# Two heads per attention step: a 1024-column exponential and product in place of two of 512 columns

### Which function is being tuned?

```python
SEQ, DEPTH, HEAD_DIM = 2048, 2, 64
DILATED_PATTERNS = ((128, 1), (512, 4), (2048, 16))   # (window, dilation)
WINDOW_B = 128

def banded_attention(q, k, v, bias, half, blk, sink=None):
    # (N, L, H, hd); query i sees the keys with |key - query| <= half
    ...
    s = jnp.einsum('nbqkgd,nbjkd->nbkgqj', qb, kw).astype(jnp.float32) * (hd ** -0.5)
    s = s + bias.reshape(Hk, G, blk, 3 * blk).astype(jnp.float32)[None, None]
    ...
    pr = jnp.exp(s - m[..., None])
    den = jnp.sum(pr, axis=-1)
    ...
    pr = (pr / den[..., None]).astype(v.dtype)
    o = jnp.einsum('nbkgqj,nbjkd->nbqkgd', pr, vw).reshape(N, Lp, Hq, hd)[:, :L]
...
def dilated_mixer(q, k, v, biases):            # branch A: 8 heads, 3 patterns
    for (w, d), bias in zip(DILATED_PATTERNS, biases):
        half = w // (2 * d)
        # positions are regrouped by residue mod d, then banded attention
        o, lse = banded_attention(to_sub(q), to_sub(k), to_sub(v), bias, half, half)
    ...                                        # patterns combined by their softmax denominators
# per layer:
qa, ka = rmsnorm(qa, qnorm_a_g[l]), rmsnorm(ka, knorm_a_g[l])    # per head of 64
ya = dilated_mixer(qa, ka, va, biases_a)
qb, kb = rmsnorm(qb, qnorm_b_g[l]), rmsnorm(kb, knorm_b_g[l])
yb, _ = banded_attention(qb, kb, vb, bias_b, WINDOW_B, WINDOW_B, sink=sink_b[l])   # branch B: 8 query heads, 2 key heads
```

### What was edited?

A step now serves two heads. Both heads' keys lie in one buffer without zeros, head 0 on partitions 0 to 63 and head 1 on 64 to 127, and each score matmul reads 64 rows. The two heads' scores go to banks 0 and 1, which are one PSUM tile of 1024 columns; one exponential and one product with Ebuf take all 1024 columns. P has three slots of 1024 columns. A group of steps takes both sums banks (2 and 3), one for each head. The steps of branch A come in another order: for each residue mod 4, one step of the pattern with dilation 16 and two of the pattern with dilation 4 go into one group of sums; then come two steps of dilation 1 for each quarter of the sequence. The values are loaded by residue in the same manner. There are 80 steps of branch A and 46 of branch B in each layer, and the product with the values runs two steps behind the scores. The dense work of a step is doubled, and normalisation by the denominators is queued 1 and 2 steps after a group instead of 3, 4 and 6. VectorE writes the normalised keys of both heads with one instruction instead of two, and GpSimd clears less memory. The core of the diff:

```diff
...
-        psb = [stack.enter_context(nc.psum_tensor(f"ps{i}", [128, 512], F32)) for i in range(8)]
+        pss = stack.enter_context(nc.psum_tensor("pss", [128, 1024], F32))
+        psb = [pss[:, 0:512], pss[:, 512:1024]] + [stack.enter_context(nc.psum_tensor(f"ps{i}", [128, 512], F32)) for i in range(2, 8)]
...
-        kbuf = [[Xb(b, u * 5120, 5120, BF16) for u in range(2)] for b in range(2)]
+        kbuf = [Xb(b, 0, 5120, BF16) for b in range(2)]
...
-        kb = [Gv(27136 + u * 4096, 4096, BF16) for u in range(2)]
+        kb = Gv(27136, 4096, BF16)
...
-        P = [YP[:, 8192 + i * 512:8192 + (i + 1) * 512] for i in range(6)]
+        P = [YP[:, 8192 + i * 1024:8192 + (i + 1) * 1024] for i in range(3)]
...
-        fills = collections.Counter()
+        bank_gate = [None] * 8
 
         def bank8():
             return rot("bank8", range(8))
 
         def take(b, sums=False):
 
-
-            fills[b] += 1
-            f = fills[b]
-            return dict(b=b, gate=(f"free{b}", f - 1) if f > 1 else None, full=None if sums else tick(f"full{b}"), free=(f"free{b}", f))
+            gate = bank_gate[b]
+            bank_gate[b] = tick(f"free{b}")
+            return dict(b=b, gate=gate, full=None if sums else tick(f"full{b}"), free=bank_gate[b])
+
+        def take_scores():
+
+            gates = bank_gate[0:2]
+            full, free = tick("full1"), tick("free1")
+            bank_gate[0] = bank_gate[1] = free
+            return dict(gates=gates, full=full, free=free)
...
-            dst = [(rows, kbuf[b][u][rows, 256 + n * 512:256 + (n + 1) * 512], False) for u, rows in ((0, U0), (1, U1))]
+            dst = [(ALLP, kbuf[b][:, 256 + n * 512:256 + (n + 1) * 512], False)]
...
-        pv_of_slot = [None] * 6
+        pv_of_slot = [None] * 3
 
         def run_steps(steps, fill, look):
+
             n = len(steps)
             for i in range(n + look):
                 if i < n:
                     st = steps[i]
                     if st.get("pre"):
                         st["pre"]()
-                    st["bank"] = take(rot("S", SB))
-                    st["ps"] = rot("P", range(6))
+                    st["bank"] = take_scores()
+                    st["ps"] = rot("P", range(3))
                     st["p_gate"] = pv_of_slot[st["ps"]]
                     st["pm"] = tick("pm")
                     put("front", st=st)
                     now[0] = i
-                    if late and late[0][0] <= i:
+                    while late and late[0][0] <= i:
                         late.popleft()[1]()
                     fill.run(st["fill"])
                 if i >= look:
                     g = st["group"]
                     first = "bank" not in g
                     if first:
-                        g["bank"] = take(rot("O", OB), True)
-                    st["pv_at"] = tick("pv")
+                        g["bank"] = [take(2, True), take(3, True)]
+                    st["pv_at"] = tick("pv", 2)
                     pv_of_slot[st["ps"]] = st["pv_at"]
-                    put("back", st=st, first=first, vt=[[vt_at[name] for name in pv[4]] for pv in st["pv"]])
+                    put("back", st=st, first=first, vt=[[vt_at[name] for name in pv[3]] for pv in st["pv"]])
                     if st["last"]:
-                        g["sums"] = st["pv_at"]
+                        g["sums"] = [("pv", st["pv_at"][1] - 1), st["pv_at"]]
                         g["post"](g)
...
+            qv, kk = qv_[buf], kbuf[buf]
+
+            def q_of(off, dims):
+                return [ap(qv[rows, :], off, dims) for rows in HALF]
+
+            def k_of(off, step):
+                return [ap(kk[rows, :], off, [[step, 128]]) for rows in HALF]
+
+            def v_of(t):
+                return [vt[:, t, 128:256], vt[:, t, 0:128]]
+
+            for r4 in range(4):
+                g = {}
+                qk, pv = [], []
+                for i in range(4):
+                    r = r4 + 4 * i
+                    c0 = i * 128
+                    qk.append((k_of(256 + r, 16), q_of(32 * r, [[512, 4], [1, 32]]), c0, c0 + 128))
+                    pv.append((v_of(37 + r), (c0, c0 + 128), lambda b, c0=c0: b[:, c0:c0 + 128], [f"vt3{r4}"]))
+                steps.append(dict(qk=qk, pv=pv, ev=(4, 128, e_rep(2 * c, 512, 128, 4)), e=2, group=g, last=False))
...
+                steps.append(dict(qk=[(k2(4), q2(3, 1), 0, 128), (k2(0), q2(0, 1), 128, 256), (k2(1), q2(0, 2), 256, 512)],
+                                  pv=[(v2(4), (0, 128), o2(3, 1), names), (v2(0), (128, 256), o2(0, 1), names), (v2(1), (256, 512), o2(0, 2), names)],
+                                  ev=(2, 256, e_rep(2 * c, 256, 256, 2)), e=1, group=g, last=False))
+                steps.append(dict(qk=[(k2(2), q2(1, 2), 0, 256), (k2(3), q2(2, 2), 256, 512)],
+                                  pv=[(v2(2), (0, 256), o2(1, 2), names), (v2(3), (256, 512), o2(2, 2), names)],
+                                  ev=(2, 256, e_rep(2 * c, 256, 256, 2)), e=1, group=g, last=True))
+
+                def post(g, r4=r4):
+                    if r4 == 0:
+                        late_flush()
+                    for u in range(2):
+                        put("sum3", g=g, u=u, r4=r4, place=region_at[2], y=("ya", total["ya"]) if total["ya"] else None)
+                        acc_at[u] = g["bank"][u]["free"]
+                    fin_hook(("r", r4), g["sums"][1])
...
+                a = 4 * Q
+                steps.append(dict(qk=[(k1(a + 4), q1(3, 1), 0, 128), (k1(a), q1(0, 1), 128, 256), (k1(a + 1), q1(0, 2), 256, 512)],
+                                  pv=[(v1(a + 4), (0, 128), o1(3, 1), vn(a + 4)), (v1(a), (128, 256), o1(0, 1), vn(a)),
+                                      (v1(a + 1), (256, 512), o1(0, 2), vn(a + 1))],
+                                  ev=(2, 256, e_rep(2 * c, 0, 256, 2)), e=0, group=g, last=False))
+                steps.append(dict(qk=[(k1(a + 2), q1(1, 2), 0, 256), (k1(a + 3), q1(2, 2), 256, 512)],
+                                  pv=[(v1(a + 2), (0, 256), o1(1, 2), vn(a + 2)), (v1(a + 3), (256, 512), o1(2, 2), vn(a + 3))],
+                                  ev=(2, 256, e_rep(2 * c, 0, 256, 2)), e=0, group=g, last=True))
...
+                    late_add(1, logs)
+                    late_add(2, inv)
+                    late_add(2, fin)
...
+                for kt in kts:
+                    sh = 128 * (1 - (kt - b))
+                    ev = Ebuf[:, 0:8, 640 + sh:640 + sh + 128]
+                    st = dict(qk=[([kb[rows, kt * 128:(kt + 1) * 128] for rows in HALF], [qb_blk(rows, b) for rows in HALF], 0, 512)],
+                              pv=[([vb[:, kt, 0:128], vb[:, kt, 64:192]], (0, 512), lambda bk: bk[:, :], [])],
+                              ev=(8, 128, ev), e=3, group=g, last=(kt == kts[-1]), b=b, kt=kt)
...
-                    st["fill"] = (tot - 4.0) / 35.0 if c == 0 else tot / 37.0
+                    st["fill"] = (tot - 4.0) / 18.0 if c == 0 else tot / 18.5
...
-            run_steps(steps, fill, 3)
+            run_steps(steps, fill, 2)
...
                     bank = st["bank"]
-                    if new(bank["gate"]):
-                        e.wait_ge(*at(bank["gate"]))
+                    for tok in bank["gates"]:
+                        if new(tok):
+                            e.wait_ge(*at(tok))
                     for lhsT, rhs, c0, c1 in st["qk"]:
-                        mm = e.matmul(psb[bank["b"]][:, c0:c1], lhsT=lhsT, rhs=rhs, start=True, stop=True)
+                        for u in range(2):
+                            mm = e.matmul(psb[u][:, c0:c1], lhsT=lhsT[u], rhs=rhs[u], start=True, stop=True)
                     mm.then_inc(sem[bank["full"][0]], 1)
                 elif kind == "back":
                     st = it["st"]
                     bank = st["group"]["bank"]
-                    if it["first"] and new(bank["gate"]):
-                        e.wait_ge(*at(bank["gate"]))
                     if new(st["pm"]):
                         e.wait_ge(*at(st["pm"]))
                     if "pair" in st and new(clr_vt[st["pair"][0]]):
                         e.wait_ge(*at(clr_vt[st["pair"][0]]))
                     if "branch_b" in st and new(vb_done[st["branch_b"]][st["kt"] // 4]):
                         e.wait_ge(*at(vb_done[st["branch_b"]][st["kt"] // 4]))
-                    for j, (lhsT, c0, c1, oap, _) in enumerate(st["pv"]):
-                        for tok in it["vt"][j]:
-                            if new(tok):
-                                e.wait_ge(*at(tok))
-                        end = j == len(st["pv"]) - 1
-                        mm = e.matmul(oap(psb[bank["b"]][:, :]), lhsT=lhsT, rhs=P[st["ps"]][:, c0:c1], start=(it["first"] and j == 0),
-                                      stop=(st["last"] and end), skip_group_check=True)
-                    mm.then_inc(sem["pv"], 1)
+                    for u in range(2):
+                        if it["first"] and new(bank[u]["gate"]):
```

(82 more changed lines are left out.)

177 lines of the change are left out of this document (61 added, 116 removed).

### What did one profiled run look like?

The page is one execution under the profiler, slowest core; times in us unless marked ns, Lnnn a source line. Parts: engine busy times, 40 slices in busy tenths (PEclk is TensorE's granted clock), DMA queues, the critical chain, the costliest instruction groups (busy, mean ns, idle before and its releaser), DMA issues.

```text
span 2286.7 us, 34182 instructions; the slowest of 8 cores (2281.0 to 2286.7 us)
## 1 busy us (share of the span) xinstructions
PE 2099.0 (92%) x11296; PEld 1028.3 (45%) x11296; DVE 1175.2 (51%) x1931; ACT 946.8 (41%) x1527; POOL 186.7 (8%) x201
## 2 busy tenths in 40 slices
PE   5887878899999999999988887798999999999998
PEld 1555533344444444444446555243444444444443
DVE  3788876565421221125856887765555112211276
ACT  4677886544321001113656778844443110011132
POOL 4110000010100000000130100000001000000000
PEclk8999999999999999999999999999999999999999
DMA  8641432455735303531253413413746532052113
GB/s 228 106 61 27 57 93 34 60 71 98 109 37 79 37 1 39 78 37 28 97 102 74 52 29 49 111 20 56 129 56 93 75 41 37 1 76 41 21 34 139
DMA packets 233795, 149.27 MB, mean 65 GB/s; under 512 B 87515, under 2 KB 211579, under 8 KB 233595
## 3 DMA queue, kind: packets, MB, share of 16 engines
q0 software_dynamic: 152240, 85.01, 29.5%
q1 hardware_dynamic: 81388, 62.08, 9.3%
HBM read 211.07 MB, written 21.00 MB: 101 GB/s over the span
## 4 chain that ended last, share of the span: by engine, by line
PE 79%; ACT 8%; issue 6%; DVE 5%; DMA 1%; ACTq 0%; DVEq 0%; SPq 0%
PE ps L1219 27%; PE ps L1124 14%; PE ps L1232 13%; PE ps L1194 5%; PE ps L1205 4%; PE ps L1244 4%; PE ps L1183 3%; PE ps L1165 3%; ACT YP L1320 2%; PE ps L1135 2%; ACT G L1327 2%; PE ps L1114 1%; DVE YP L1453 1%; PE ps L1253 1%; PE ps L1145 1%
## 5 line engine op out<-in xcount | busy, mean ns | idle before, releaser
L1219 PE MATMUL ps<-hT,ring 128*128 128x512 bf16 x2816 | 608.8, 379 | 0.0
L1124 PE MATMUL ps<-hT,ring 128*128 128x512 bf16 x1856 | 490.3, 389 | 26.2 <-ACT scr L1338 13.2
L1219 PEld LDWEIGHTS ps<-hT,ring 128*128 128x128 bf16 x2816 | 275.3, 98 | 332.5
L1320 ACT ACTIVATE YP<-ps 128x512 bf16<-128x512 f32 x504 | 290.7, 591 | 187.8 <-PE ps L1165 182.5
L1346 ACT ACTIVATE scr<-ps 128x512 f32<-128x512 f32 x176 | 95.5, 595 | 629.9 <-PE ps L1219 629.8
L1509 DVE TENSOR_TENSOR G<-ps,scr 128x512 bf16<-128x512 f32 x176 | 113.3, 686 | 465.6 <-PE ps L1219 465.6
L1232 PE MATMUL ps<-G,YP 128*128 128x512 bf16 x1408 | 305.2, 379 | 0.0
L1124 PEld LDWEIGHTS ps<-hT,ring 128*128 128x128 bf16 x1856 | 179.7, 100 | 198.7 <-issue 44.5
L1183 PE MATMUL ps<-YP,G 128*128 128x128 bf16 (+2 forms) x1272 | 201.8, 260 | 66.2 <-DVE X L1439 27.6
L1430 DVE TENSOR_TENSOR YP<-YP,Ebuf 128x512 bf16<-128x512 bf16 x504 | 202.6, 421 | 103.6 <-ACT YP L1320 100.3
L1232 PEld LDWEIGHTS ps<-G,YP 128*128 128x128 bf16 x1408 | 137.6, 98 | 166.3
(11 more groups left out here) (89 smaller groups left out, 1853.1 us busy)
## 6 DMA issues: line engine op xcount, KB each, us to landing
ring<-w_in POOLq DMA_DIRECT2D x42, 512.0 KB, 9.3
X<-x SPq DMA_DIRECT2D x16, 1024.0 KB, 18.6
YP<-w_ffn_down POOLq DMA_DIRECT2D x8, 1408.0 KB, 18.5
ring<-w_ffn_gate POOLq DMA_DIRECT2D x20, 512.0 KB, 8.5
ring<-w_ffn_up POOLq DMA_DIRECT2D x20, 512.0 KB, 10.2
ring<-w_out POOLq DMA_DIRECT2D x8, 1024.0 KB, 10.7
xscr<-X SPq DMA_DIRECT2D x8, 1024.0 KB, 4.2
X<-xscr SPq DMA_DIRECT2D x8, 1024.0 KB, 14.5
```

What stands on the lines that cost most here:

```text
L1124: mm = e.matmul(psb[bank["b"]][:, :], lhsT=it["lhsT"], rhs=it["rhs"], start=(k == 0), stop=(k == 7))
L1219: mm = e.matmul(psb[bank["b"]][:, :], lhsT=it["W"][:, wi, k, it["mi"] * 128:(it["mi"] + 1) * 128], rhs=hc(k, n), start=(k == 0), stop=(k = ...
L1320: e.activation(out=P[st["ps"]], in_=psb[bank["b"]][:, :], func=AF.Exp).then_inc(sem[bank["free"][0]], 1)
```

### How fast was the old version?

| | before |
|---|---|
| time, median of 3 runs | 2289.53 us |
| span of the profiled execution, slowest core | 2286.7 us |
| spans of the 8 cores | 2281.0 to 2286.7 us |
| TensorE matmuls, busy | 2099.0 us (92%) |
| VectorE, busy | 1175.2 us (51%) |
| ScalarE, busy | 946.8 us (41%) |
| GpSimd, busy | 186.7 us (8%) |

### Faster or slower?

Change in run time: +1.3%.

| | before | after |
|---|---|---|
| time, undisturbed runs | 2288.2 to 2289.5 us | 2320.6 and 2322.3 us |
| ratio to before, 95% interval | | 1.0132 [1.0088, 1.0177] |
| span of the profiled execution, slowest core | 2286.7 us | 2319.1 us |
| ScalarE busy | 946.8 us | 929.7 us |
| VectorE busy | 1175.2 us | 1120.3 us |

The after column leaves out three of five runs, in which one die ran slower. The last three lines are taken from the starts of TensorE's instructions, median of the eight cores: branch A from its first score matmul to the first of branch B, then to the first merge matmul, then to the first one of SwiGLU. The dense parts between the mixers took the same in both kernels (585.9 and 585.6 us from the first SwiGLU matmul to the next layer's attention).

A forecast was written before the change was run, and what follows sets the result against it. VectorE and ScalarE were taken to bound attention; their savings, at most 40 to 60 us, were halved for coarser buffering. Sum: 2290 - 28 = 2262 us, range 2215 to 2310 us.

The forecast's parts named there:

- the key drains: VectorE in attention: 40 key drains disappear, which gives about 30 us at some 750 ns each.
- I take off half for coarser buffering: Attention steps: half the paced engines' 40 to 60 us lost to one score tile, paired sums banks and crowded normalisation.
- VectorE and ScalarE set the pace: Attention, about 600 us in two layers: only shortening these two engines' lists, or their waits, counts.
- the exponentials and bias products: Attention steps: 1024-column instructions save 39 us on ScalarE and, as an estimate, another 39 us on VectorE.
- The price of a 1024-column exponential: ScalarE in attention: one exponential of 1024 columns should take about 1027 ns, against 591 ns for 512.
- the saving of 39 us on ScalarE: Attention: 504 exponentials become 252 of 1024 columns, saving 155 ns a pair, 39 us in all.
- each pair of steps gives back 0.26 us: TensorE's attention scores: two heads' matmuls side by side give back 65 us in all, little of it on the path.
- The strongest way to the other side: Attention steps: a serial score-exponential round loses 0.4 us in each of 252 steps, 101 us against 39 saved, giving 2350 us.
- The largest chance, 0.61: Whole kernel: time within 2% of before; faster by over 2% had chance 0.27, slower by over 2% 0.12.

### Why was the prediction wrong?

The main cause is the coarser hand-off between the engines, which cost far more than was taken off for it. The measured parts are one 1024-column score tile that scores and exponential use in turns (17 us, wide instructions included), and an order of branch A in which sums and normalisations crowd together (19 us; with the normalisation queued one step later the changed kernel took 9 us less). Kernels that differ step by step give the sizes, in medians:

- 2289.5 us before.
- 2296.9 us with two heads in a step but a bank of scores for each head, exponentials and products of 512 columns, scores of 128 rows (which sum both heads' products, so they stand for the time alone) and the old order: +7 us.
- 2313.9 us when the two banks become one tile with wide exponentials and products: +17 us.
- 2332.4 us when branch A also takes the new order: +19 us.
- 2321.5 us when the scores go to 64 rows, which is the changed kernel: -11 us.

The first step holds a gain as well. With the keys padded again, 128-row scores and all else as in the change, the kernel took 25 us more, for 40 key drains on VectorE. If they are worth as much in the first step (an estimate), about 32 us of cost stand against them. What makes them up was not taken apart: sums banks taken in pairs, three slots of P, a look-ahead of two and the earlier normalisation are in it.

So by these figures the gains are some 41 us (25 from the key drains, 11 from the 64 rows, 5 from the wide instructions), and the costs some 73 us (22 for the tile without its wide instructions, 19 for the order, 32 not taken apart). The prices of tile and order come from kernels with 128-row scores. Taking the new order back with 64-row scores gained 15 us.

Point by point:

- "I take off half for coarser buffering." This is the step that failed most. The mechanisms were named rightly (one score tile, both sums banks, the crowded dilation-1 steps), but they were put at about 28 us, without a row behind the half, and came to some 73 us. With that in its place, and all gains as forecast, the sum of the prediction turns into a loss: 2290 - 56 + 73 = 2307 us.
- "VectorE and ScalarE set the pace, and dense matmuls are fed in between, so only what shortens those two engines' lists, or their waits, counts." This failed for the exponentials and bias products. They were to give 39 us on each engine. With both cut back to 512 columns, all else as in the change, the kernel took only 5 us more, though VectorE had 28 us and ScalarE 15 us more to do. (The product with the values waited only for its own half there, so the 5 us are net of what that gave.) It held for the key drains: 30 us were forecast, and 34 us of them were worth 25. A busy share of 86 and 87% on two engines did not tell which of their instructions others waited for. The two lists got shorter by 55 and 17 us, and the attention stages longer: in branch A of layer 0 VectorE was busy for 164 us of 233, before for 184 us of 222.
- The price of a 1024-column exponential (1027 ns forecast, 1021 measured) and product (687 assumed, 689 measured) was right, the saving of 39 us on ScalarE was not. Exponentials of 512 columns overlap when they stand back to back: with its exponentials cut back to 512 columns the changed kernel kept ScalarE busy with 504 of them for 272.5 us, with 252 wide ones for 257.2 us. In the kernel before it was 290.7 us, but ScalarE's whole busy time fell by only 17 us. VectorE's saving by the products was 28 us of busy time.
- "If matmuls on the two halves of the rows run side by side, each pair of steps gives back 0.26 us." They do run side by side, but a change between 64-row and 128-row matmuls costs 0.10 us each time, twice a step: 0.21 us won, 0.20 us paid. With 64-row scores in the kernel before, where nothing can run side by side, this cost and a longer time at the low clock made the kernel take 1.026 times as long. Within the change 64 rows were still worth 11 us against 128. Behind the first half of branch B, where TensorE hardly waits, both took 250 to 252 us a layer; 8 of the 11 us arose in branch A (232 us a layer against 236), by a path that was not resolved.
- The strongest way to the other side, a serial round of scores and exponential that loses 101 us in 252 steps, is a part of what happened, at 17 us, or some 22 without the gain of the wide instructions. In the changed kernel TensorE's own wait for the tile was 25.2 us, before 27.4; waits for the sums came ahead of it.
- The largest chance, 0.61, was for a change within 2%, and 1.3% slower lies in it. That is no support for the working: a gain was forecast, and gains and costs that were both mis-sized came out on the other side.
- Not foreseen: TensorE spent about 168 us at 1.2 GHz, before about 104 us. That looked like the whole loss (64 us at half speed is 32 us of work), but with 128-row scores it was about 121 us and the kernel was 11 us slower. What the clock cost by itself was not isolated. (The times are worked out from the mean granted clock c: 2 x (1 - c) x span.)

### What carries over to other kernels?

When three engines each show about 80% busy in a pipelined stage, test first which of their instructions others wait for. Here 28 us of bias products and 15 us of exponentials together were worth about 5 us, and 34 us of key drains on the same VectorE were worth 25. A wider instruction that needs its whole tile free turns two alternating buffers into one taken in turns, and that cost 17 us here, net of what the wide instructions gave. One pair of 64-row matmuls between 128-row matmuls gains about what the two changes of height cost; whether a longer run of them pays was not measured. Where buffers are released by an engine that also does long work off the path, put the release first in its queue: one such move gave branch A 8 us a layer and the kernel 9 us, as the first half of branch B gave 5 us a layer back.

### What did the hardware show that was not expected?

- A change of matmul height exposes the weight load: starts stood 0.31 to 0.32 us apart, and 0.21 us between 512-column matmuls of one height.
- Half-height matmuls went with more time at the low clock although TensorE waited less. With 64-row scores in the kernel before, it was 186 us against 104, while TensorE's waits for the sums copy, the product and the exponential fell from 27.6, 27.4 and 27.4 us to 18.7, 7.5 and 10.0 us. The first half of branch B (layer 0) ran at a granted clock of 0.72, against 0.92 before:

```profile
318.00:394.00 76.00, 70.30 (x200) 17.42 (x201) 54.57 (x105) 60.33 (x109) 3.97 (x6) 0.72 0.37 84
```

TensorE counts as busy for 70.3 us of 76 there, and for 50.2 us of 66 in the kernel before. Part of that is the clock itself: in this stretch the dense 512-column matmuls counted 379 ns at full clock and 634 ns at half. Whether the height or the small holes at its changes let the clock fall was not separated.
- Exponentials of 512 columns back to back overlap: 593 ns each, and the second of a pair starts 494 ns after the first. On average that left 541 ns of busy time each (272.5 / 504).
- Times of instructions on one engine were not worth the same: 34 us of key drains on VectorE moved the kernel by 25 us, 28 us of bias products with 15 us of exponentials by 5 us.
